# Inputs scaled by the norm once, and fourteen of eighteen projection units evacuated by ScalarE instead of VectorE

## The chip, the cores and the metric

The kernel runs on all 8 cores of one Trainium2 chip. Every core runs the same program on its own slice of the work; the cores do not talk to each other. The metric is device time in microseconds (us) of the slowest core.

## The reference, cut to what matters

One inference step of a two-layer hybrid encoder in float32, for a prompt of 512 tokens and 8 sample streams of 16 tokens. Layer 0 projects the normed input to 18 tiles of 128 columns; 14 tiles feed an RWKV-7 mixer, 4 feed a diagonal state-space mixer (S5). Layer 1 is attention. Both layers end in a squared-ReLU MLP. The part that the change touches is this:

```
def rms_norm(x, g):
    y = x * rsqrt(mean(x * x, axis=-1, keepdims=True) + RMS_EPS)
    return y * g

def ab_layer(x, g_norm, p, ...):
    z = rms_norm(x, g_norm) @ p['w_in']            # D_MODEL 1024 -> 14 * 128 + 4 * 128 columns
    oa = rwkv7_mix(z[..., :A_COLS], ...)           # token shift, low ranks, chunked recurrence
    ob = s5_mix(z[..., A_COLS:], ...)              # B u, associative scan, Re(C h) + D u, GELU, GLU
    return x + concatenate([oa, ob]) @ p['w_out'], ...
```

The factor rsqrt(mean(x*x)) belongs to the token and not to the channel. It can therefore be applied to the products z or to the inputs x; the result is the same.

## The kernel before, in words

Each core holds T = 528 tokens (512 of the prompt up to its own chunk, 16 of its sample stream), stored transposed: 128 channels on the partitions, tokens along the row, KT = 8 such tiles. ScalarE makes `XNB` = x times the norm's gain, 8 tiles of 128x528 (`norm_high`). TensorE starts to multiply these at once, before the norm itself is known. VectorE sums the squares, TensorE adds over channels, ScalarE takes the root, VectorE the reciprocal: `RSTD`, 128x528.

The input projection is cut into 18 units of 128 output columns (`IN_TILES` gives the order), two to a weight slot of 1 MB. A unit is two spans of 264 tokens, each in a PSUM bank of its own, with 8 matmuls each; the five `SHORT_TILES` need only the last 146 tokens, one span. From unit 4 on, units use banks 0 and 1 or 2 and 3 in turn, so unit u can start only when unit u − 2 has been evacuated (`unit_evac`, counted in order). `evac_in(u)` on VectorE multiplies the products by `RSTD` on the way out of PSUM, into `Z` (RWKV tiles) or `UF` (the four S5 tiles, units 2 to 5).

The S5 mixer runs beside the projection. On TensorE its steps are put between the matmuls of later units at fixed places (`S5_AT`: for example the first end states after the first matmul of unit 8, the first kernel within the second half of unit 8, the first outputs in unit 11, the third end states in unit 12). Every engine runs its instructions strictly in the order written out by hand, with semaphores between engines; what a wait holds up is everything that stands behind it on the same engine.

- ScalarE (`in_stage` at line 1343): `u_out(a)` issues the store of the S5 input tile a to DRAM, `u_in(a)` waits for that store and issues 8 transfers that read it back in another layout; ScalarE's queue issues these itself. Between them: `inputs_apart`, `transposed_powers`, `ends` (copies for S5), the GELU pieces, and the first RWKV steps.
- VectorE (`in_stage` at line 2000): S5 tables (`tables`, `inputs`, `turns`), powers, states, and the evacuations at fixed places in between.
- SyncE: loads the weight slots of the projection (`load_in`), then the first slots of the dense part (`load_slot`), and the Toeplitz blocks of S5 by way of DRAM (`toeplitz`).

After unit 17 TensorE goes on to the RWKV recurrence (`front(0)`): it transposes tokens (`by_token`), ScalarE copies them out (`tiles`, line 1496), VectorE masks the Gram blocks (`tile_gm`). The dense part follows, with its weights streamed by SyncE.

Of the kernel before, what the change touches and what calls it, by code (L numbers as in the profile page):

```python
# [7 lines left out]
ACT = mybir.ActivationFunctionType  # L8
AX = mybir.AxisListType

P = 128
# [4 lines left out]
HALF = T // 2  # L16
NPAIR = 4
# [77 lines left out]
def hybrid_step(nc, xT, w, wd, prm, cst, shift, w2a2, g2, wglu, bc5, h05, s0, ckT, cv, cko, cvo,  # L95
                y, o_shift, o_srw, o_prw, o_s5p, o_s5s, o_kv, o_ck, o_cv):
    with ExitStack() as ctx:
        def sb(name, shape, dt=F32, c=ctx):
            return c.enter_context(nc.sbuf_tensor(name, shape, dt))
# [50 lines left out]
        sb("PAD5", [P, KT * T])  # L150
# [62 lines left out]
        in_ring = [WR[:, 0], WR[:, 1], EX[:, :]] + [WB[:, i] for i in range(4)] + [RB[:, 3], WR[:, 1]]  # L213
        ring = ([EX[:, :], WB[:, 1], WB[:, 2], WB[:, 3], WR[:, 1], XF[:, 0:SLOT], XF[:, SLOT:2 * SLOT], WB[:, 0], WR[:, 0]]
# [47 lines left out]
        def in_spans(tile):  # L262

            return [(0, T - SHORT, T)] if tile in SHORT_TILES else [(0, 0, HALF), (1, HALF, T)]
# [116 lines left out]
        def _(sp):  # L381
# [33 lines left out]
            for n in range(2, N_IN - 1):  # L415
                load_in(n)
# [4 lines left out]
            load_slot(0)  # L421
            toeplitz(0)
            sp.wait_ge(unit_done, 10)
            load_slot(1)
            toeplitz(1)
            sp.wait_ge(unit_done, 12)
            load_slot(2)
            toeplitz(2)
            sp.wait_ge(unit_done, 14)
            load_slot(3)  # L430
            toeplitz(3)
# [35 lines left out]
        def _(pe):  # L467
# [33 lines left out]
            def slot(i, first=None, between=None):  # L501
# [3 lines left out]
                for j in range(2):  # L505
# [8 lines left out]
                    spans = in_spans(IN_TILES[2 * i + j])  # L514
                    for h, lo, hi in spans:
                        out = PS[:, bank + h, 0:hi - lo]
                        for k in range(KT):
                            last = mm(out, wt[:, k, wc], XNB[:, k, lo:hi], start=(k == 0), stop=(k == KT - 1))  # L518
# [714 lines left out]
        def _(act):  # L1233
# [108 lines left out]

            def in_stage():
# [4 lines left out]
                u_in(1)  # L1348
                u_out(2)
                inputs_apart(0)  # L1350
                transposed_powers(0)
                u_in(2)
                u_out(3)
                ends(0)
                u_in(3)
                inputs_apart(1)
                transposed_powers(1)
                ends(1)
                inputs_apart(2)
                gelu_square(0)  # L1360
                gelu_tanh(0)
                transposed_powers(2)
                ends(2)
                inputs_apart(3)
                gelu_square(1)
                gelu_tanh(1)
                transposed_powers(3)
                ends(3)
                act.dma_start(W2[:, :], w2a2).then_inc(lowrank_in, 16)
                gelu_square(2)  # L1370
                gelu_tanh(2)
                act.wait_ge(hs_ready, 4)
                mix_shift(12, TL[:, 0])
                mix_shift(4, RKV[:, 1])
                low_ranks()
                mix_shift(8, RKV[:, 2])
                low_rank(0, 0)
# [6 lines left out]
                mix_shift(13, TL[:, 1], D0)  # L1384
                gelu_square(3)
                gelu_tanh(3)

# [611 lines left out]

# [521 lines left out]
```

## Time and profile before

| | |
|---|---|
| median of 3 runs | 594.36 us (593.56 to 602.43) |
| the profiled execution | 601.24 us |
| span of its slowest core (core 6) | 599.4 us |
| busy share of the span: TensorE, VectorE, ScalarE | 92%, 44%, 27% |
| spans of all cores | 591.8 to 599.4 us |

The span runs from the first to the last instruction of a core. Times in the rows count from its start. Busy TensorE says only that matmuls were in flight. A timeline merges like instructions that follow each other into one row; a long matmul counts as two records. In brackets stands the idle time ahead of the row and what ended it. A name with a small q (ACTq, SPq) is an engine's own queue, which issues transfers.

### The profile page before, as it was taken

The page shows a single profiled execution, that of the slowest core. Times are in us where ns is not written, and L with a number is a line of the kernel's source. Part 1 is how long each engine was busy: PE and PEld are TensorE (multiplying, and loading weights), DVE is VectorE, ACT ScalarE, POOL GpSimd, SP SyncE. Part 2 cuts the span into 40 slices and gives each one's busy share as a digit, 9 for nine tenths or more (in the row PEclk, how much of TensorE's full clock was granted, in tenths as well). Part 3 has the DMA queues.
Part 4 walks back from the last instruction along what each step waited for, and adds up shares of the span by engine and source line. Part 5 has one row for each costly group of instructions (what it writes and reads, how often), then busy time and mean ns, then how long its engine had stood idle before and what let it go on. Part 6 is the DMA issues. An engine that isn't in the chain of part 4 may idle for free.

```text
span 599.4 us, 20193 instructions; the slowest of 8 cores (591.8 to 599.4 us)
## 1 busy us (share of the span) xinstructions
PE 548.8 (92%) x9212; PEld 496.9 (83%) x9212; DVE 263.1 (44%) x812; ACT 163.2 (27%) x411; POOL 1.6 (0%) x6
## 2 busy tenths in 40 slices
PE   4999696999999989899999999999998898878898
PEld 3888585776788877778789999999997798878898
DVE  2666989985667676674432111100005821111000
ACT  4500112115466555635422111100001431111000
POOL 0000000000000000000000000000000000000000
PEclk9999999799999999999999999999999878777788
DMA  8998433031111000000099999998777749999800
GB/s 211 315 317 255 70 71 104 37 114 43 28 18 47 3 5 5 5 4 4 6 291 325 339 342 337 337 320 301 262 267 260 245 153 317 311 306 293 250 11 10
DMA packets 35252, 104.02 MB, mean 174 GB/s; under 512 B 18144, under 2 KB 21568, under 8 KB 24032
## 3 DMA queue, kind: packets, MB, share of 16 engines
q1 hardware_dynamic: 25952, 98.07, 51.3%
q10 hardware_dynamic: 9152, 4.64, 3.5%
q8 instruction: 72, 1.18, 0.8%
q14 instruction: 12, 0.10, 0.1%
q0 software_dynamic: 64, 0.03, 0.0%
HBM read 100.16 MB, written 2.80 MB: 172 GB/s over the span
## 4 chain that ended last, share of the span: by engine, by line
PE 73%; DVE 8%; DMA 7%; issue 4%; ACT 3%; ACTq 2%; SPq 2%; DVEq 0%
PE PS L1089 24%; PE PS L1091 17%; PE PS L518 8%; DMA u_rows<-UF 4%; PE PS L811 3%; ACTq L1276 2%; DMA CS<-in_cst 2%; PE PS L830 2%; PE PS L1024 2%; PE PS L735 2%; PE PS L832 1%; SPq L387 1%; PE PS L592 1%; PE PS L709 1%; PE PS L1103 1%
## 5 line engine op out<-in xcount | busy, mean ns | idle before, releaser
L2269 DVE TENSOR_TENSOR XR<-PS,XR 128x144 f32<-128x144 f32 (+1 forms) x32 | 8.6, 275 | 122.0 <-PE PS L1089 66.9
L2278 DVE SCALAR_TENSOR_TENSOR H<-PS,RSTD 128x144 f32<-128x144 f32 (+1 forms) x64 | 17.6, 275 | 93.5 <-PE PS L1089 49.6
L1574 ACT ACTIVATE H<-H 128x144 f32<-128x144 f32 (+1 forms) x64 | 19.0, 296 | 94.6 <-DVE H L2278 94.5
L518 PE MATMUL PS<-XNB,WB 128*128 128x264 f32 (+1 forms) x192 | 44.2, 383 | 0.0
L518 PEld LDWEIGHTS PS<-XNB,WB 128*128 128x128 f32 x192 | 34.9, 203 | 6.2 <-issue 0.6
L518 PE MATMUL PS<-XNB,WR 128*128 128x264 f32 x128 | 31.9, 401 | 0.0
L1564 ACT ACTIVATE XG<-XR,PR 128x144 f32<-128x144 f32 (+1 forms) x24 | 9.5, 395 | 77.8 <-DVE XR L2269 77.6
L518 PEld LDWEIGHTS PS<-XNB,WR 128*128 128x128 f32 x128 | 24.1, 193 | 4.6 <-DVE Z L1667 0.3
L1425 ACT ACTIVATE TT<-PS 128x512 f32<-128x512 f32 (+1 forms) x40 | 20.4, 553 | 17.1 <-PE PS L832 16.8
L811 PE MATMUL PS<-TT,GM 64*64 64x64 f32 x640 | 23.5, 222 | 1.4 <-DVE TT L2128 1.4
L1091 PE MATMUL PS<-H,RB 128*64 128x80 f32 x448 | 20.7, 266 | 2.7 <-issue 2.7
L811 PEld LDWEIGHTS PS<-TT,GM 64*64 64x64 f32 x640 | 20.5, 134 | 2.8 <-DVE TT L2128 1.9
L832 PE MATMUL PS<-TT,XM 64*64 64x64 f32 x640 | 22.7, 220 | 0.1
L1091 PEld LDWEIGHTS PS<-H,RB 128*64 128x64 f32 x448 | 20.1, 165 | 3.0 <-issue 3.0
L1091 PE MATMUL PS<-XG,RB 128*64 128x80 f32 x448 | 19.0, 250 | 2.1 <-issue 2.1
L1089 PE MATMUL PS<-XG,WB 128*128 128x144 f32 x160 | 20.9, 293 | 0.0
L1089 PEld LDWEIGHTS PS<-XG,WB 128*128 128x128 f32 x160 | 20.7, 197 | 0.2
L832 PEld LDWEIGHTS PS<-TT,XM 64*64 64x64 f32 x640 | 20.2, 135 | 0.7 <-DVE XM L2117 0.7
L495 PE MATMUL PS<-XNB,WR 128*128 128x264 f32 (+1 forms) x48 | 13.8, 455 | 7.7 <-DMA WR<-in_w 6.2
L1091 PEld LDWEIGHTS PS<-XG,RB 128*64 128x64 f32 x448 | 18.2, 151 | 3.0 <-issue 2.8
L1089 PE MATMUL PS<-XG,RB 128*128 128x144 f32 x160 | 20.1, 286 | 0.0
L1089 PE MATMUL PS<-H,WB 128*128 128x144 f32 x160 | 20.1, 286 | 0.0
(439 smaller groups left out, 1192.3 us busy)
## 6 DMA issues: line engine op xcount, KB each, us to landing
WB<-in_wd SPq DMA_DIRECT2D x24, 1024.0 KB, 8.1
RB<-in_wd SPq DMA_DIRECT2D x24, 1024.0 KB, 8.7
WR<-in_wd SPq DMA_DIRECT2D x12, 1024.0 KB, 8.6
XF<-in_wd SPq DMA_DIRECT2D x12, 1024.0 KB, 10.2
EX<-in_wd SPq DMA_DIRECT2D x6, 1024.0 KB, 7.2
WB<-in_w SPq DMA_DIRECT2D x4, 1024.0 KB, 19.8
XF<-in_xT SPq DMA_DIRECT2D x8, 264.0 KB, 8.2
WR<-in_w SPq DMA_DIRECT2D x2, 1024.0 KB, 12.7
```

The lines of the kernel that those rows point to most:

```text
L495: last = mm(PS[:, 2 * j + h, 0:hi - lo], wt[:, k, j * P:(j + 1) * P], XNB[:, k, lo:hi], start=(k == 0), stop=(k == KT - 1))
L518: last = mm(out, wt[:, k, wc], XNB[:, k, lo:hi], start=(k == 0), stop=(k == KT - 1))
L735: last = tr(PS[0:n, b, a * P:(a + 1) * P], x[:, cols], IDN)
L811: last = mm(PS[half(c), BANK[g], at:at + 64], GM[far, g, u % 2, 0, u // 2], TT[far, g, 1, u], start=True, stop=True)
L830: mm(PS[half(1 - c), BANK[g] + 1, cols], TT[half(c), g, 0, u], XM[half(c), g, u], start=True, stop=True)
L832: last = mm(PS[half(c), BANK[g], cols], XM[half(c), g, u], TT[half(c), g, 0, u], start=True, stop=True)
L1024: return mm(PS[:, j, 0:ND], wt, XA[:, k], start=(k == AB_ORDER[0]), stop=(k == LAST_K))
L1089: return mm(out, wt, x, start=first, stop=last)
L1091: ins = mm(out[half(c)], wt[:, half(c)], x, start=first, stop=last)
L1425: last = fn(TT[:, g, 0:n].rearrange("p a u k -> p a (u k)"), PS[:, BANK[g]:BANK[g] + n, 0:256], ACT.Copy)
L1574: fn(H[:, i, 0:n_cols], H[:, i, 0:n_cols], ACT.Square).then_inc(h_ready, 1)
L2278: stt(H[:, i, 0:n_cols], PS[:, bank, 0:n_cols], 0.0, RD[:, 0:n_cols], ALU.max, M).then_inc(tile_evac, 1)
```

## The change

A second input buffer `XN2` takes the place of an unused one. VectorE fills it with `XNB` times `RSTD`, 8 products of 128x528, between its evacuations 0, 1 and 2. Units 4 to 17 multiply `XN2`, in spans of 256 and 272 tokens. Their products are final, so `evac_in` moves to ScalarE for them, as plain copies, each at a place of its own in ScalarE's order; VectorE keeps units 0 to 3. Weight slot 7 can no longer lie where `XN2` now is; it takes the place of slot 2 and is loaded after unit 5. The first four dense slots change places, and their loads are issued one step later.

```
 ...
+EVEN = NP_TOK // 2
 ...
         with ExitStack() as c1:
             RB = sb("RB", [P, 4, SLOT], F32, c1)
         XNB = sb("XNB", [P, KT, T])
-        sb("PAD5", [P, KT * T])
+        XN2 = sb("XN2", [P, KT, T])
         with ExitStack() as c3:
             Z = sb("Z", [P, A_TILES, ZW], F32, c3)
             UF = sb("UF", [P, 4, L5, NC5], F32, c3)
 ...
             QS = sb("QS", [P, KT, ST], F32, c7)
             SM = sb("SM", [P, 2, 5, 5], F32, c7)
             XO = sb("XO", [P, KT, NO], F32, c7)
-        in_ring = [WR[:, 0], WR[:, 1], EX[:, :]] + [WB[:, i] for i in range(4)] + [RB[:, 3], WR[:, 1]]
-        ring = ([EX[:, :], WB[:, 1], WB[:, 2], WB[:, 3], WR[:, 1], XF[:, 0:SLOT], XF[:, SLOT:2 * SLOT], WB[:, 0], WR[:, 0]]
+        in_ring = [WR[:, 0], WR[:, 1], EX[:, :]] + [WB[:, i] for i in range(4)] + [EX[:, :], WR[:, 1]]
+        ring = ([WB[:, 1], WB[:, 2], WB[:, 3], EX[:, :], WR[:, 1], XF[:, 0:SLOT], XF[:, SLOT:2 * SLOT], WB[:, 0], WR[:, 0]]
                 + [RB[:, i] for i in range(4)])
         X = XF[:, 0:KT * T].rearrange("p (k t) -> p k t", k=KT)
 ...
         FOURTHS = [slice(32 * c, 32 * c + 32) for c in range(4)]
-        def in_spans(tile):
-
-            return [(0, T - SHORT, T)] if tile in SHORT_TILES else [(0, 0, HALF), (1, HALF, T)]
+        def in_spans(tile, at=HALF):
+
+            return [(0, T - SHORT, T)] if tile in SHORT_TILES else [(0, 0, at), (1, at, T)]
         def sem(name):
             return ctx.enter_context(nc.semaphore(name))
 ...
             for k in range(KT):
                 sp.wait_ge(x_in[k], 16)
-            for n in range(2, N_IN - 1):
+            for n in range(2, N_IN - 2):
                 load_in(n)
             sp.wait_ge(unit_done, 4)
             load_in(N_IN - 1)
             sp.dma_start(WG, wglu).then_inc(glu_w_in, 16)
             sp.wait_ge(unit_done, 6)
-            load_slot(0)
+            load_in(N_IN - 2)
             toeplitz(0)
             sp.wait_ge(unit_done, 10)
-            load_slot(1)
+            load_slot(0)
             toeplitz(1)
             sp.wait_ge(unit_done, 12)
-            load_slot(2)
+            load_slot(1)
             toeplitz(2)
             sp.wait_ge(unit_done, 14)
+            load_slot(2)
+            toeplitz(3)
+            sp.wait_ge(unit_done, 16)
             load_slot(3)
-            toeplitz(3)
             for a in range(4):
                 sp.wait_ge(g_out, a + 1)
                 sp.dma_start(YD[a], YO[:, a]).then_inc(gd_out, 16)
 ...
                     if bank == 4:
                         pe.wait_ge(rms_ready, 1)
                     wc = slice(j * P, (j + 1) * P)
-                    spans = in_spans(IN_TILES[2 * i + j])
+                    x = XNB if i == 1 else XN2
+                    spans = in_spans(IN_TILES[2 * i + j], HALF if i == 1 else EVEN)
                     for h, lo, hi in spans:
                         out = PS[:, bank + h, 0:hi - lo]
                         for k in range(KT):
-                            last = mm(out, wt[:, k, wc], XNB[:, k, lo:hi], start=(k == 0), stop=(k == KT - 1))
+                            if i == 2 and j == 0 and h == 0:
+                                pe.wait_ge(xn_ready, KT + k + 1)
+                            last = mm(out, wt[:, k, wc], x[:, k, lo:hi], start=(k == 0), stop=(k == KT - 1))
                             if h == len(spans) - 1 and k == KT - 1:
                                 last.then_inc(unit_done, 1)
                             if between:
 ...
                 o(fn(TL[:, 1, 0:ND], TL[:, 1, 0:ND], ACT.Tanh, scale=0.5))
                 fn(TL[:, 1, 0:ND], TL[:, 1, 0:ND], ACT.Copy, bias=0.5, scale=0.5).then_inc(lora_act, 1)
+            def evac_in(u):
+
+                act.wait_ge(unit_done, u + 1)
+                tile, bank = IN_TILES[u], 2 * (u % 2)
+                ps, low = PS[:, bank:bank + 2, 0:EVEN], PS[:, bank + 1, EVEN:T - EVEN]
+                if tile in SHORT_TILES:
+                    n = SHORT - ST
+                    fn(Z[:, tile, 1 + NP_TOK - n:1 + NP_TOK], PS[:, bank, 0:n], ACT.Copy)
+                    last = fn(Z[:, tile, 2 + NP_TOK:ZW], PS[:, bank, n:SHORT], ACT.Copy)
+                elif tile < A_TILES:
+                    fn(Z[:, tile, 1:1 + NP_TOK].rearrange("p (h t) -> p h t", h=2), ps, ACT.Copy)
+                    last = fn(Z[:, tile, 2 + NP_TOK:ZW], low, ACT.Copy)
+                else:
+                    uf = UF[:, tile - A_TILES]
+                    fn(uf[:, :, 0:NCP].rearrange("p t (h c) -> p h t c", h=2), ps.rearrange("p h (c t) -> p h t c", t=L5), ACT.Copy)
+                    last = fn(uf[:, :, NCP:NC5], low.rearrange("p (c t) -> p t c", t=L5), ACT.Copy)
+                last.then_inc(unit_evac, 1)
+
             def in_stage():
                 u_out(0)
                 u_in(0)
                 u_out(1)
                 u_in(1)
+                evac_in(4)
                 u_out(2)
+                evac_in(5)
+                u_out(3)
+                evac_in(6)
                 inputs_apart(0)
                 transposed_powers(0)
                 u_in(2)
-                u_out(3)
+                evac_in(7)
                 ends(0)
                 u_in(3)
+                evac_in(8)
                 inputs_apart(1)
+                evac_in(9)
                 transposed_powers(1)
                 ends(1)
+                evac_in(10)
                 inputs_apart(2)
                 gelu_square(0)
+                evac_in(11)
                 gelu_tanh(0)
                 transposed_powers(2)
                 ends(2)
+                evac_in(12)
                 inputs_apart(3)
                 gelu_square(1)
+                evac_in(13)
                 gelu_tanh(1)
                 transposed_powers(3)
+                evac_in(14)
                 ends(3)
                 act.dma_start(W2[:, :], w2a2).then_inc(lowrank_in, 16)
                 gelu_square(2)
+                evac_in(15)
                 gelu_tanh(2)
                 act.wait_ge(hs_ready, 4)
                 mix_shift(12, TL[:, 0])
+                act.wait_ge(unit_evac, 16)
                 mix_shift(4, RKV[:, 1])
                 low_ranks()
                 mix_shift(8, RKV[:, 2])
+                evac_in(16)
                 low_rank(0, 0)
                 rate_in(0)
                 mix_shift(0, RKV[:, 0], D0)
 ...
                 decays(0)
                 kk_root(0)
                 mix_shift(13, TL[:, 1], D0)
+                evac_in(17)
                 gelu_square(3)
                 gelu_tanh(3)
+                act.wait_ge(unit_evac, 2 * N_IN)
             def glu(j):
                 act.wait_ge(glu_done, j + 1)
 ...
                 dve.wait_ge(ln_sum, 3 * p + 3)
                 tt(XA[:, p], PS[:, ln_bank(p), 0:ND], LC(p), M).then_inc(ab_out, 1)
+            def normed(lo, hi):
+                for k in range(lo, hi):
+                    tt(XN2[:, k], XNB[:, k], RSTD, M).then_inc(xn_ready, 1)
+
             def in_stage(steps):
                 tables, inputs, turns = steps, s5_inputs(), s5_turns()
 ...
                 next(tables)
                 next(tables)
                 evac_in(0)
+                normed(0, 4)
+                evac_in(1)
+                normed(4, KT)
                 next(turns)
+                evac_in(2)
                 next(tables)
-                evac_in(1)
-                evac_in(2)
                 next(inputs)
                 evac_in(3)
                 next(inputs)
-                evac_in(4)
                 next(turns)
                 next(turns)
                 next(turns)
                 s5_powers(0)
-                evac_in(5)
-                evac_in(6)
                 s5_outs(0)
-                evac_in(7)
-                s5_powers(1)
                 next(turns)
                 next(turns)
                 next(turns)
+                s5_powers(1)
                 dve.wait_ge(ud_out[1], 16)
                 dve.wait_ge(ud_out[2], 16)
                 o(v.memset(RHO[:, :, :, 0:1], 0.0))
                 for hs in HSS:
                     o(v.memset(hs, 0.0))
-                evac_in(8)
                 s5_kernel(0)
                 s5_states(0)
-                evac_in(9)
                 s5_outs(1)
                 s5_powers(2)
-                evac_in(10)
                 s5_kernel(1)
                 s5_states(1)
-                evac_in(11)
                 gelu_arg(0)
                 s5_outs(2)
                 gelu_out(0)
                 s5_powers(3)
-                evac_in(12)
                 s5_states(2)
-                evac_in(13)
                 s5_kernel(2)
                 gelu_arg(1)
                 s5_outs(3)
                 gelu_out(1)
-                evac_in(14)
                 s5_states(3)
-                evac_in(15)
                 s5_kernel(3)
                 gelu_arg(2)
                 gelu_out(2)
 ...
                 dve.wait_ge(unit_evac, 2 * N_IN - 2)
                 last_columns(0, 10)
                 mix_in(3, 8, RKV[:, 2]).then_inc(mixed, 1)
-                evac_in(16)
                 decay_sums(0)
                 mix_in(4, 0, RKV[:, 0], D0).then_inc(r_mixed, 1)
                 rates(0)
 ...
                 removals(0).then_inc(feat_ready, 1)
                 gelu_arg(3)
                 gelu_out(3)
-                evac_in(17)
             def tile_gm(p, g):
 ...
```

## Rows read from the trace of the kernel before

**Rows 1.** Timeline of TensorE: start, us, engine, line, operation, count, idle before.

```profile
37.58 14.40 PE L518 MATMUL PS<-XNB,EX 128*128 128x264 f32 x64
51.82 7.53 PE L518 MATMUL PS<-XNB,WB 128*128 128x264 f32 x34
...
64.55 1.16 PE L545 MATMUL PS<-XF,M 128*64 128x66 f32 x32 [2.14 <-ACT M L1291]
...
72.42 0.67 PE L556 MATMUL PS<-XF 128*32 128x128 f32 x16 [2.51 <-ACT UF L1312]
...
91.41 0.27 PE L571 MATMUL PS<-UF,XF 128*32 128x36 f32 x8 [2.00 <-DMA XF<-g_rows]
...
105.48 2.03 PE L545 MATMUL PS<-XF,M 128*64 128x66 f32 x32 [4.03 <-ACT M L1291]
```

**Rows 2.** Chain that ended last, in order of time: start, us, what.

```profile
34.81 0.55 DVE UF L1672
35.38 8.65 DMA u_rows<-UF
...
49.14 9.13 DMA u_rows<-UF
...
62.18 3.32 DMA u_rows<-UF
```

**Rows 3.** Timeline of ScalarE, 44 to 63 us.

```profile
44.14 4.96 ACTq L1276 DMA_DIRECT2D XF<-u_rows  x8
...
58.28 3.86 ACTq L1276 DMA_DIRECT2D XF<-u_rows  x8
...
62.67 0.63 ACT L1300 ACTIVATE XF<-BB 64x128 f32<-64x128 f32 x2 [38.43 <-issue]
```

**Rows 4.** Timeline of VectorE, 29 to 50 us.

```profile
29.50 0.43 DVE L1665 TENSOR_TENSOR Z<-PS,RSTD 128x264 f32<-128x264 f32 x1
...
32.84 0.23 DVE L1687 TENSOR_TENSOR TM<-PW 128x64 f32<-128x64 f32 x1
...
33.90 0.29 DVE L1662 TENSOR_TENSOR Z<-PS,RSTD 128x130 f32<-128x130 f32 x1
...
48.77 0.69 DVE L1786 TENSOR_TENSOR TM<-PW,BB 128x512 f32<-128x512 f32 x1
49.38 0.68 DVE L1787 TENSOR_TENSOR TM<-PW,BB 128x512 f32<-128x512 f32 x1
```

**Rows 5.** Groups by line, 25 to 165 us: count, busy us, mean ns, idle before.

```profile
L1291 ACT ACTIVATE M<-PS 128x512 f32<-128x512 f32 x8 | 4.3, 593 | 2.1 <-PE PS L534 2.1
...
L1665 DVE TENSOR_TENSOR Z<-PS,RSTD 128x264 f32<-128x264 f32 x9 | 3.9, 433 | 11.9 <-PE PS L518 11.8
```

**Rows 6.** Transfers issued by SyncE at 38.1 and 52.0: size, us to landing.

```profile
WR<-in_wglu SPq DMA_DIRECT2D x1, 1024.0 KB, 16.9
...
EX<-in_wd SPq DMA_DIRECT2D x1, 1024.0 KB, 7.2
```

**Rows 7.** Busy us by engine in stretches, then granted TensorE clock, DMA share, GB/s.

```profile
70.00:75.00 5.00, 2.58 (x23) 2.01 (x24) 4.90 (x11) 0.97 (x3) 0.00 (x0) 0.89 0.41 81
75.00:80.00 5.00, 5.00 (x26) 4.34 (x25) 3.63 (x12) 0.61 (x2) 0.00 (x0) 0.77 0.46 69
...
105.00:110.00 5.00, 4.52 (x38) 3.91 (x39) 4.93 (x9) 1.42 (x4) 0.00 (x0) 0.50 0.24 98
```

**Rows 8.** Timelines of ScalarE and TensorE around the end of the stage.

```profile
156.09 1.28 ACT L1330 ACT_TABLE_LOAD   x1
...
160.39 0.59 ACT L1496 ACTIVATE TOK<-PS 16x512 f32<-16x512 f32 x1 [2.46 <-PE PS L735]
...
159.75 0.27 PE L735 MATMUL PS<-CS,BETA 128*16 128x128 f32 x1
...
161.69 0.27 PE L735 MATMUL PS<-CS,BETA 128*128 128x128 f32 x1
```

More of the change, by code:

```diff
@@ L16 @@
 HALF = T // 2
+EVEN = NP_TOK // 2
 NPAIR = 4
@@ L212, in hybrid_step @@
             XO = sb("XO", [P, KT, NO], F32, c7)
[L213 to L214 removed]
+        in_ring = [WR[:, 0], WR[:, 1], EX[:, :]] + [WB[:, i] for i in range(4)] + [EX[:, :], WR[:, 1]]
+        ring = ([WB[:, 1], WB[:, 2], WB[:, 3], EX[:, :], WR[:, 1], XF[:, 0:SLOT], XF[:, SLOT:2 * SLOT], WB[:, 0], WR[:, 0]]
                 + [RB[:, i] for i in range(4)])
@@ L414, in _ @@
                 sp.wait_ge(x_in[k], 16)
-            for n in range(2, N_IN - 1):
+            for n in range(2, N_IN - 2):
                 load_in(n)
@@ L513, in slot @@
                     wc = slice(j * P, (j + 1) * P)
-                    spans = in_spans(IN_TILES[2 * i + j])
+                    x = XNB if i == 1 else XN2
+                    spans = in_spans(IN_TILES[2 * i + j], HALF if i == 1 else EVEN)
                     for h, lo, hi in spans:
@@ L517, in slot @@
                         for k in range(KT):
-                            last = mm(out, wt[:, k, wc], XNB[:, k, lo:hi], start=(k == 0), stop=(k == KT - 1))
+                            if i == 2 and j == 0 and h == 0:
+                                pe.wait_ge(xn_ready, KT + k + 1)
+                            last = mm(out, wt[:, k, wc], x[:, k, lo:hi], start=(k == 0), stop=(k == KT - 1))
                             if h == len(spans) - 1 and k == KT - 1:
@@ L1341, in gate_rank, with evac_in @@
                 fn(TL[:, 1, 0:ND], TL[:, 1, 0:ND], ACT.Copy, bias=0.5, scale=0.5).then_inc(lora_act, 1)
+            def evac_in(u):
+                act.wait_ge(unit_done, u + 1)
+                tile, bank = IN_TILES[u], 2 * (u % 2)
+                ps, low = PS[:, bank:bank + 2, 0:EVEN], PS[:, bank + 1, EVEN:T - EVEN]
+                if tile in SHORT_TILES:
+                    n = SHORT - ST
+                    fn(Z[:, tile, 1 + NP_TOK - n:1 + NP_TOK], PS[:, bank, 0:n], ACT.Copy)
+                    last = fn(Z[:, tile, 2 + NP_TOK:ZW], PS[:, bank, n:SHORT], ACT.Copy)
+                elif tile < A_TILES:
+                    fn(Z[:, tile, 1:1 + NP_TOK].rearrange("p (h t) -> p h t", h=2), ps, ACT.Copy)
+                    last = fn(Z[:, tile, 2 + NP_TOK:ZW], low, ACT.Copy)
+                else:
+                    uf = UF[:, tile - A_TILES]
+                    fn(uf[:, :, 0:NCP].rearrange("p t (h c) -> p h t c", h=2), ps.rearrange("p h (c t) -> p h t c", t=L5), ACT.Copy)
+                    last = fn(uf[:, :, NCP:NC5], low.rearrange("p (c t) -> p t c", t=L5), ACT.Copy)
+                last.then_inc(unit_evac, 1)
             def in_stage():
@@ L1998, in finish_5, with normed @@
                 tt(XA[:, p], PS[:, ln_bank(p), 0:ND], LC(p), M).then_inc(ab_out, 1)
+            def normed(lo, hi):
+                for k in range(lo, hi):
+                    tt(XN2[:, k], XNB[:, k], RSTD, M).then_inc(xn_ready, 1)
             def in_stage(steps):
```

56 lines of the change are left out of this document (31 added, 25 removed).

## The prediction

> **What bounds the kernel now.** The profiled execution took 601.24 us (span 599.4); the three plain runs have a median of 594.36. My sum is a difference within the profiled execution, and I carry it to the median unchanged. The table of busy time comes first: TensorE is busy 92% of the span, VectorE 44%, ScalarE 27%. The edit lies in the first 165 us, so I read that stretch engine by engine. There TensorE runs units 4 and 5 without a gap from 37.6 and goes straight on to unit 6 at 51.8 [rows 1]. Its waits come afterwards: 2.14 us before the S5 end states, 2.51 before the first S5 kernel, 2.00 before the first S5 output, 4.03 before the third set of end states. No wait names the evacuation of a unit. The reader should see from this that TensorE is not short of free banks before the change.
>
> The chain of waits gives the other thread [rows 2]. The second half of unit 2's evacuation on VectorE (34.81) releases the first u store; that store takes 8.65 us, the second 9.13, and only the third is fast, 3.32. ScalarE issues all of them and stands in its queue for each: the reading back of u takes it from 44.14 to 49.10, then from 58.28 to 62.14, and its first computation after the norm starts at 62.67, after 38.43 us that end in nothing but its own queue [rows 3]. That idle time costs nothing today, for nobody else waits for ScalarE before about 62.
>
> **The change, part by part.**
>
> *Eight multiplies on VectorE.* Two neighbouring 128x512 products of SBUF tiles start 0.61 us apart [rows 4]; for 528 columns that is 0.63, so eight take 5.0 us. They stand between evacuations 0 and 2, the first four behind evacuation 0, which starts at 29.50. The table step from 32.84 to unit 1's evacuation at 33.90, 1.06 us, now follows evacuation 2 instead of preceding it. So the first u store is issued 5.0 − 1.06 = 3.9 us later, at 39.3. The eight inputs are complete at about 35.5, before unit 4 needs them at 37.6: no cost on TensorE, with 2 us of cover.
>
> *Evacuations 4 to 17 on ScalarE.* A 128x512 copy out of PSUM costs ScalarE 0.59 us [rows 5]; with the short second copy I take 0.8 per full unit. On VectorE the first halves of nine such evacuations cost 3.9 us [rows 5]; with second halves and the u units I put the fourteen that move at some 10 us, twice what the multiplies cost. What matters is the place. Evacuation 4 stands behind the second reading back of u, and unit 6 needs unit 4's bank. So I follow ScalarE: store 0 at 39.3; ScalarE goes on at 39.3 + 8.75 (issue to the next instruction in [rows 2, 3]) = 48.0; eight issues of 4.96 in all, 53.0; store 1 lands 5.5 later, 58.5; eight issues of 3.86, 62.4; evacuation 4, 0.8: 63.2. Unit 6 then starts at 63.2 instead of 51.8: **+11.4 us** in which TensorE has nothing else in its order.
>
> The 5.5 us for store 1 is the soft number. Its bounds are 3.32 (store 2, beside an almost empty queue) and 9.13 (store 1 today). Today it flies beside the rest of the gate weights, which land at 38.1 + 16.9 = 55.0, and the first dense slot, issued at 52.0 and landed 7.2 later [rows 6]. After the change one megabyte less was queued ahead, so the gate weights should be in some 3 us earlier, about 51.7, and only the eighth slot, issued at 52, is beside the store until 57 to 58. I take a landing near that end. With the bounds evacuation 4 ends at 61.0 or 66.8.
>
> The Trainium skill (DMA: Bandwidth & Descriptors, Queues, rings and completion order) says that each DMA engine alternates between the queues that have work, packet by packet. By that one load beside the store shares with it as fully as several would, so store 1 would be nearer to today's time and the sum about 3.6 us higher, an estimate of 604.5.
>
> *The clock after the stall.* After the 4.03 us wait the granted clock was 0.50 (the lower level, 1.2 GHz) for all of 105 to 110 [rows 7], which costs half of those 5 us. I take the same 2.5 us after a wait of 11 us: **+2.5**, between 0 and 3.
>
> *What the delay swallows.* From unit 6 on TensorE is late, while u, the tables and the S5 powers no longer are. The waits of 2.14, 2.51 and 2.00 go [rows 1], because their releasers (the copy of the transposed powers, the first end states, the Toeplitz store) move back by less than TensorE does: **−6.65**. ScalarE still has to reach the first end states behind the third reading back of u, with about a microsecond to spare. The slow clock of 70 to 80 (0.89 and 0.77 granted [rows 7], 5 × 0.11 + 5 × 0.23 = 1.7) belongs to those waits: **−1.7**. From the second S5 kernel on the 4.03 us wait stays. It is the chain kernel, VectorE's states, tanh, transposed powers, end states at 105.48, which begins with TensorE itself; only unit 11's evacuation leaves it, 0.29 and a short one: **−0.4**. Up to unit 17 I find each bank free ahead of its need, as the evacuation of a unit has the next unit to hide under; the tightest is unit 10, about 1 us, whose bank waits for an evacuation behind the fourth reading back.
>
> *The end of the stage.* Evacuation 17 now stands ahead of the last GELU square and tanh on ScalarE, which today run before unit 17 has ended at 159.75: table load at 156.09 [rows 8]. After unit 17 ScalarE does 0.8 of evacuation, 0.3 of square, waits for VectorE's 0.3 while it loads its table (1.28), then 0.3 of tanh; the first token copy starts about 2.75 after unit 17, where it stood at 160.39, 0.65 after. Its 0.6 us done, the third token transposes start 3.35 after unit 17 instead of 1.94 (161.69): **+1.4**, between 0.5 and 2.1. VectorE's last GELU step comes before its Gram masks and is late by about as much; the two lie side by side.
>
> *SyncE.* Slot 7 is loaded once unit 5 is done (about 52) instead of at 22, and is used by unit 14 past 115: nothing. The dense slots 0 to 3 are issued later, the Toeplitz store 3 ahead of slot 3: their readers come long after, or earlier than today. TensorE's columns are the same (256 + 272 against 264 + 264).
>
> Sum: 11.4 + 2.5 − 6.65 − 1.7 − 0.4 + 1.4 = +6.5 us. **601 us** (607.7 for an execution like the profiled one).
>
> **Rivals.**
>
> *A: slower by more, through ScalarE's queue.* Store 1 takes 9.13 again, so unit 6 starts at 66.8 (+15.0), clock 3.0, and reading back u costs 5 us each time, so unit 10's bank comes some 2.4 us late; end 2.1: 15.0 + 3.0 + 2.4 − 8.35 − 0.4 + 2.1 = +13.7, 608 us. For it: both stores that run beside weights take about 9 today. Against it: the queue is shorter. It decides from evacuation 4 later than about 65.
>
> *B: faster, because the u stores come through unhindered.* If both take 3.4 and the reading back 3.86 each, evacuation 4 ends at 39.3 + 3.4 + 3.86 + 3.4 + 3.86 + 0.8 = 54.6; unit 6 is 2.8 late, the clock stays up, and the swallowed 8.35 us remain: 2.8 − 8.35 − 0.4 + 1.4 = −4.5, 590 us. It decides from evacuation 4 earlier than about 58. Against it: weights are on the queue until at least 51.7, and the first store is in the thick of them.
>
> *C: the delay is absorbed entirely.* VectorE, freed of ten microseconds, gets so far ahead that the 4.03 us wait goes as well: 6.5 − 4.0 = +2.5, 597 us. Against it: that chain starts at TensorE's own second kernel.
>
> *D: nothing moves*, if VectorE's waits for units were what TensorE waits for in the end. Then the relief of VectorE and the multiplies cancel, 594 us; no wait of TensorE in [rows 1] supports it.
>
> **Numbers.** Forecast (598 to 605) 0.60; A 0.14; C 0.12; B 0.09; D 0.05. About 2% (12 us) is what a measurement of this kernel tells from no change. Faster by over 2% would need more than B gives: 0.03. Slower by over 2% is most of A: 0.12. Within: 0.85. The range from 594 to 606.5 takes in the forecast with its bounds, C, D and the lower edge of A, and leaves out B and most of A.
>
> **What would show it.** In the changed profile: the first u store issued near 39; TensorE idle before unit 6 for about 11 us, released by ScalarE's copy of unit 4; the granted clock at the lower level shortly after; none of the first three S5 waits; the 4 us wait before the third end states still there; and the first token copy about 2.7 us behind unit 17. The prediction is wrong if unit 6 starts before 58 or after 67, if another unit waits for its bank for more than 2 us, or if the 4 us wait is gone.

## The result, and the profile after

**Slower.** The changed kernel took 609.09 us (median of 6 runs, 605.30 to 611.33), the kernel before 597.13 (6 runs, 593.56 to 602.43) on the same chip: a ratio of 1.0185, with a 95% interval of 1.0122 to 1.0248. That is slower clear of the noise; whether by more than 2% stays open. The forecast was +6.5 us; the ratio is worth 11.0 us on 597.13, the two medians differ by 12.0. The profiled execution after took 609.83 us (span 608.0, slowest core 5). In some executions the cores of one die run at a lower clock and take longer: the ratios here leave those out, and marks read from such an execution are medians of the other die's four cores.

The head of the page shows what to expect of averages. TensorE's share fell from 92% to 90%, VectorE's from 44% to 43%, and ScalarE's rose from 27% to 28%: fourteen evacuations changed engine, and the table of busy time hardly says so.

```profile
span 608.0 us, 20192 instructions; the slowest of 8 cores (596.5 to 608.0 us)
PE 546.2 (90%) x9212; PEld 493.9 (81%) x9212; DVE 258.8 (43%) x784; ACT 170.5 (28%) x439; POOL 1.6 (0%) x6
```

The timeline of TensorE on core 5 (start, us, engine, line, operation, count; in brackets the idle time ahead and its releaser) answers to [rows 1]:

```profile
36.80 14.40 PE L524 MATMUL PS<-XN,EX 128*128 128x256 f32 x64
62.72 10.05 PE L524 MATMUL PS<-XN,WB 128*128 128x256 f32 x34 [11.51 <-ACT UF L1364]
...
96.27 0.27 PE L577 MATMUL PS<-UF,XF 128*32 128x36 f32 x8
...
110.14 2.03 PE L551 MATMUL PS<-XF,M 128*64 128x66 f32 x32 [3.90 <-ACT M L1297]
```

Units 4 and 5 run as before; then TensorE stands for 11.51 us until ScalarE has copied unit 4 out (9.5 to 12.8 on the eight cores). The three waits before the first S5 output have gone: that row, at 96.27, has no bracket. The wait of about 4 us before the third end states is still there.

The chain that ended last, in order of time, shows where the 11.5 us come from; it answers to [rows 2]:

```profile
37.93 0.54 DVE UF L1712
...
38.49 8.60 DMA u_rows<-UF
...
51.15 7.00 DMA u_rows<-UF
...
61.90 0.60 ACT UF L1363
62.50 0.09 ACT UF L1364
62.58 0.14 issue
```

Two stores of u and two readings back now lie between VectorE's evacuation and TensorE's unit 6. On ScalarE's own timeline the copy of unit 4, ready since the end of unit 4 at about 44, is the first computation behind those transfers. The idle time ahead of it ended in nothing but ScalarE's queue, as in [rows 3], but now TensorE stands behind it:

```profile
58.17 3.68 ACTq L1282 DMA_DIRECT2D XF<-u_rows  x8
61.90 0.60 ACT L1363 ACTIVATE UF<-PS 128x512 f32<-128x512 f32 x1 [38.43 <-issue]
```

The end of the stage, first ScalarE and then TensorE, answers to [rows 8]:

```profile
165.07 0.60 ACT L1359 ACTIVATE Z<-PS 128x512 f32<-128x512 f32 x1 [7.51 <-PE PS L524]
...
165.94 1.28 ACT L1336 ACT_TABLE_LOAD   x1
...
167.47 1.05 ACT L1536 ACTIVATE TOK<-PS 16x512 f32<-16x512 f32 x2
...
164.87 0.27 PE L741 MATMUL PS<-CS,BETA 128*16 128x128 f32 x1
...
168.09 0.33 PE L741 MATMUL PS<-CS,BETA 128*128 128x128 f32 x1 [1.11 <-ACT TOK L1536]
```

The copy of unit 17 stands ahead of the last GELU, and the table load, which ran under unit 17 before, now follows it. The third token transposes come 3.22 us after the first ones (168.09 − 164.87) instead of 1.94.

There is one wait that the prediction did not speak of. TensorE stands for the input load of the residual sum, and SyncE's queue shows why:

```profile
195.47 0.33 PE L916 MATMUL PS<-S,GS 64*64 64x64 f32 x4 [2.87 <-DMA XR<-in_xT]
...
145.51 22.79 SPq L437 DMA_DIRECT2D y_rows<-YO x4
170.15 19.08 SPq L442 DMA_DIRECT2D YF<-y_rows  x32
189.27 0.64 SPq L443 DMA_DIRECT2D XR<-in_xT  x1
```

The load stands in SyncE's order behind 32 transfers that relay y, and those wait for the store of the last y, which waits for the last GELU. Before the change SyncE issued this load at 181.23 (core 6).

**One page is one core.** The page shows the slowest core. To compare the kernels I read four marks on all eight cores of each profiled execution. They are the first transposes of S5 powers, the first S5 output, the first token transposes, and the first product that needs that input load. Medians over the cores:

| kernel | powers | first S5 output | first tokens | input needed |
|---|---|---|---|---|
| before | 58.2 | 87.8 | 156.8 | 184.3 |
| changed | 72.6 | 96.3 | 164.5 | 194.3 |
| difference | +14.4 | +8.5 | +7.7 | +10.1 |

Both kernels do the same work after the last mark, and +10.1 there is close to the 11 us of the runs. It does not follow that the two profiled executions differ by as much: behind that mark the median core still took 412.7 us before, at a mean granted clock of 0.935, and 406.6 after, at 0.958, so that the spans differ by 4.7 us on the median core and by 8.6 on the slowest. I read the change from the marks, which lie ahead of that stretch. The first S5 output before the change came at 86.4 to 88.1 on five cores and at 89.5 to 91.4 on three; core 6, on which the sum was made, is the 91.41. The rows of core 1 before the change show the difference to [rows 1]:

```profile
65.14 1.16 PE L545 MATMUL PS<-XF,M 128*64 128x66 f32 x32 [3.94 <-ACT M L1291]
93.53 1.09 PE L518 MATMUL PS<-XNB,WB 128*128 128x264 f32 x2 [1.46 <-DVE Z L1667]
102.99 1.25 PE L545 MATMUL PS<-XF,M 128*64 128x66 f32 x32 [2.22 <-ACT M L1291]
```

Up to the first S5 output core 1 waits 3.94 us where core 6 waits 2.14 + 2.51 + 2.00 = 6.65. Its unit 6 had started 1.2 us earlier as well (50.61 against 51.82). It had less for the delay to swallow.

### The profile page after: what moved, and what is told of

It is laid out like the page before. It is cut to its first block, busy times and chain, and to the rows that moved or that the text cites. A ratio compares the mean times of both kernels' runs of the same rounds, so it can differ in the third digit from the quotient of the medians.

```text
span 608.0 us, 20192 instructions; the slowest of 8 cores (596.5 to 608.0 us)
## 1 busy us (share of the span) xinstructions
PE 546.2 (90%) x9212; PEld 493.9 (81%) x9212; DVE 258.8 (43%) x784; ACT 170.5 (28%) x439; POOL 1.6 (0%) x6
## 4 chain that ended last, share of the span: by engine, by line
PE 69%; DVE 9%; DMA 7%; SPq 5%; issue 5%; ACT 3%; ACTq 1%; DVEq 0%
PE PS L1095 23%; PE PS L1097 17%; PE PS L524 10%; SPq L442 3%; DMA u_rows<-UF 3%; PE PS L817 2%; DMA CS<-in_cst 2%; PE PS L1030 2%; PE PS L836 1%; PE PS L741 1%; ACTq L1282 1%; PE PS L715 1%; DMA XR<-in_xT 1%; PE PS L1109 1%; PE PS L838 1%
## 5 line engine op out<-in xcount | busy, mean ns | idle before, releaser
L524 PE MATMUL PS<-XN,WB 128*128 128x256 f32 (+2 forms) x192 | 44.7, 386 | 11.5 <-ACT UF L1364 11.5
L524 PEld LDWEIGHTS PS<-XN,WB 128*128 128x128 f32 x192 | 35.2, 205 | 18.1 <-issue 12.5
L524 PE MATMUL PS<-XN,EX 128*128 128x256 f32 (+1 forms) x128 | 30.7, 391 | 0.0
L524 PEld LDWEIGHTS PS<-XN,EX 128*128 128x128 f32 x128 | 23.7, 190 | 4.1 <-issue 0.2
L817 PE MATMUL PS<-TT,GM 64*64 64x64 f32 x640 | 24.8, 229 | 1.4 <-DVE TT L2160 1.4
L817 PEld LDWEIGHTS PS<-TT,GM 64*64 64x64 f32 x640 | 21.8, 141 | 2.8 <-DVE TT L2160 1.9
L1097 PE MATMUL PS<-XG,WB 128*64 128x80 f32 x448 | 20.2, 256 | 1.0 <-issue 1.0
L1097 PEld LDWEIGHTS PS<-XG,WB 128*64 128x64 f32 x448 | 19.2, 156 | 2.2 <-issue 2.1
L1097 PE MATMUL PS<-H,RB 128*64 128x80 f32 x448 | 19.2, 257 | 0.9 <-issue 0.9
## 6 DMA issues: line engine op xcount, KB each, us to landing
WR<-in_w SPq DMA_DIRECT2D x2, 1024.0 KB, 10.6
```

Of the source, the lines that this page charges most:

```text
L524: last = mm(out, wt[:, k, wc], x[:, k, lo:hi], start=(k == 0), stop=(k == KT - 1))
L817: last = mm(PS[half(c), BANK[g], at:at + 64], GM[far, g, u % 2, 0, u // 2], TT[far, g, 1, u], start=True, stop=True)
L1097: ins = mm(out[half(c)], wt[:, half(c)], x, start=first, stop=last)
```

## The experiments

Two theories stood at the start. **Q**: the loss is the place of two evacuations in ScalarE's order (unit 4 behind a reading back, unit 17 ahead of the last GELU). **W**: the loss is the work, eight products more and slower copies on an engine that also issues transfers. The runs came in three batches on three chips: copies first, GELU first, both orders and the wait alone (median of the kernel before: 612.31); cushion, input load, earlier store and the first run with all mended (600.91); products alone and the second run with all mended (605.17). Ratios are always to the kernel before on the same chip.

**The copies first.** Undoes the front half of Q and nothing else:

```
                 u_out(1)
-                u_in(1)
                 evac_in(4)
-                u_out(2)
                 evac_in(5)
+                u_in(1)
+                u_out(2)
                 u_out(3)
```

> The changed kernel with ScalarE's copies of units 4 and 5 moved ahead of the second reading back of u (they then stand right behind the issue of the second u store, at about 51.5 us, when unit 4 has long been done and unit 5 is just done). Nothing else differs. Theory Q (the order of ScalarE's queue): TensorE's wait ahead of unit 6, 9.5 to 11.5 us in the changed kernel, falls under 1.5 us, the first S5 outputs go back from 96 to about 88 to 90 us, and 7 to 8 of the some 11 us come back: about 1.005 of the kernel before (600 us). Theory W (the work itself: ScalarE's copies, the second input buffer or the other places of the weight slots cost the time wherever they stand): the wait goes but less than 3 us come back, 1.015 or more.

Measured: 0.9996 (0.9956 to 1.0035). The first S5 output came at 88.2, which is 8.1 us ahead of the changed kernel. Moving two copies ahead of one reading back takes back the whole front delay; unit 6 still waits 1.7 us (median) for unit 4's bank. The products and the copies themselves are all still there, so W cannot carry the front.

**The last GELU first.** Undoes the other half:

```
-                evac_in(17)
                 gelu_square(3)
                 gelu_tanh(3)
+                evac_in(17)
```

> The changed kernel with ScalarE's copy of unit 17 moved behind the last GELU square and tanh, as those stood before the change. Theory Q: the first token copy no longer waits for the table load, the last rows of the S5 output leave about 8 us earlier, SyncE's 32 transfers and the input load behind them end earlier, and TensorE's wait of up to 3 us for that load is gone: 3 to 4 us come back, about 1.012. Theory W: no change, 1.0185. The wait ahead of unit 6 stays as it is in both.

Measured: 1.0104 (1.0048 to 1.0159). From the first token transposes to the product that needs the input load it took 26.3 us, as in the kernel before (26.3), against 29.5 in the changed one. So this one place costs 3.2 us, more than twice the 1.4 of the forecast, because it holds back the last y, and the input load with it. The front delay is untouched (first S5 output at 95.5).

**Both orders.** The two edits together.

> Both moves of ScalarE's copies together. Theory Q: the sum of both, 0.995 to 1.003 of the kernel before; the whole loss was the place of three copies in ScalarE's queue, and the relief of VectorE is worth next to nothing. Theory W: 1.012 or more. A third possibility, G: the relief of VectorE is a gain that was masked, then it is faster than before by 1% or more.

Measured: 0.9963 (0.9927 to 0.9998); marks 88.4, 156.5 and 183.9 against 87.8, 156.8 and 184.3 before. The changed work in another order costs nothing on balance, with the relief of VectorE counted in. Theory W falls.

**The wait alone.** The kernel before, with TensorE held ahead of unit 6 until ScalarE has issued the second reading back (a small copy behind it signals):

```
+                if i == 3:
+                    pe.wait_ge(u_read, 1)
 ...
                 u_in(1)
+                fn(KN[:, 18:19], prm_col("eps"), ACT.Copy).then_inc(u_read, 1)
```

> The kernel before, all else as it was (VectorE evacuates, one input buffer), with one wait more: unit 6 on TensorE waits until ScalarE has issued the second reading back of u, which ended at 62 us. A small copy of one column on ScalarE carries the signal. Theory Q: a wait of about 10 us ahead of unit 6, of which the later waits swallow 2 to 4 on a typical core, and the lower clock adds 1 to 3; the end of the stage is not touched: +6 to +8 us, 1.010 to 1.013. If nearly all of it were swallowed, as the sum of the prediction had it for the profiled core (8.35 of it), it would be +3 to +5, 1.005 to 1.008. Theory W: the wait alone is swallowed, under 1.004.

Measured: 1.0164 (1.0118 to 1.0209), above the range that I expected. TensorE's stall on core 0 is the same 11.6 us. On cores 6 and 7 it is only 2.5 and 4.7, as units 4 and 5 took 17.11 us there instead of 14.40; still, unit 6 starts at 62.2 by median, close to the 62.9 of the changed kernel. But the first S5 output came at 101.5, 13.7 us later than before instead of 8.5. VectorE's timeline on core 0 says why:

```profile
71.20 0.43 DVE L1669 TENSOR_TENSOR Z<-PS,RSTD 128x264 f32<-128x264 f32 x1 [18.72 <-PE PS L521]
```

VectorE's evacuation of unit 6 stands ahead of its S5 outputs and powers, so VectorE stood still for 18.72 us and did that work after the stall. On every core TensorE then waits 4.6 us more, at 87 to 91, for VectorE's evacuation of a unit. In the changed kernel the evacuations are not in VectorE's order, and it works through the stall (busy for 4.83 of the 5 us from 55 to 60 on core 5).

**The wait with a cushion.** The same wait, with VectorE's evacuations of units 6 and 7 moved behind its first S5 outputs and three table turns:

```
                 evac_in(5)
-                evac_in(6)
                 s5_outs(0)
-                evac_in(7)
-                s5_powers(1)
                 next(turns)
                 next(turns)
                 next(turns)
+                evac_in(6)
+                evac_in(7)
+                s5_powers(1)
```

> The kernel before with unit 6 held until ScalarE has issued the second reading back of u, as in the run with the wait alone, but with VectorE's evacuations 6 and 7 moved behind the first S5 outputs and the three table turns, so that VectorE works through the stall instead of waiting for unit 6. Theory: the wait alone cost more than the changed kernel (first S5 output 13.7 us later instead of 8.5) because VectorE stood still behind unit 6; with the cushion the first S5 output comes at 96 to 97 and the ratio is 1.008 to 1.013. Rival: the extra cost has another cause and the ratio stays at 1.016.

Measured on core 0, TensorE:

```profile
63.05 10.55 PE L521 MATMUL PS<-XNB,WB 128*128 128x264 f32 x34 [12.70 <-issue]
97.10 0.27 PE L574 MATMUL PS<-UF,XF 128*32 128x36 f32 x8
```

The stall is 12.70 us on this core, and the first S5 output comes 34 us after its end, at 97.10. The wait alone gave 101.16 on its core 0 after a stall of 11.59. By medians the stretch from the start of unit 6 to the first S5 output takes 33.4 us, as it does in the changed kernel (33.4), against 39.3 with the wait alone: what VectorE can do during the stall is worth 5.9 us. So the kernel before, given this one wait and an order in which VectorE works through it, pays behind the stall what the changed kernel pays. The first S5 output comes at 94.6, earlier than the 96 to 97 expected, partly because unit 6 starts at 61.5 here. No ratio stands for this run, as too few of its timings can be compared.

**The input load first.** The changed kernel with one line of SyncE moved ahead of the y stores:

```
+            sp.dma_start(XR[:, :, :], xT[:, :, D0:T]).then_inc(xr_in, 16)
             for a in range(4):
                 sp.wait_ge(g_out, a + 1)
 ...
-            sp.dma_start(XR[:, :, :], xT[:, :, D0:T]).then_inc(xr_in, 16)
```

> The changed kernel with one line moved on SyncE: the load of the next inputs stands ahead of the y stores instead of behind the 32 relayout transfers. Theory: the extra step at the end of the stage is a load queued behind transfers that wait for the last GELU, and TensorE's wait of 2.87 us ahead of the first dense product goes; time 0 to 3 us below the changed kernel, ratio to the kernel before 1.013 to 1.018. Rival: the wait stays or is taken over by another transfer, ratio 1.0185, the changed kernel's own. The stall ahead of unit 6 stays 10 to 12 us in both.

Measured: 1.0158 (1.0069 to 1.0247), which alone would not separate the two cases. The trace does: the wait is gone on all eight cores. From the first token transposes to that product it now takes 27.56 us on each of them, against a median of 29.53 in the changed kernel. The load behind the relay cost 2.0 us. What is left above 26.31 before, 1.25, is the order of unit 17's copy and the table load.

**The store earlier.** The changed kernel with all eight products behind evacuation 2:

```
                 evac_in(0)
-                normed(0, 4)
                 evac_in(1)
-                normed(4, KT)
+                evac_in(2)
+                normed(0, KT)
                 next(turns)
-                evac_in(2)
                 next(tables)
```

> The changed kernel with all eight products behind evacuation 2 on VectorE, so that the first u store is issued some 5 us earlier (near 33 or 34 instead of 38.5), with ScalarE's order untouched. Theory: the stall ahead of unit 6 is the sum of store, reading back, store, reading back, and moves with its first term: 11.5 becomes 5 to 7, unless the second store then lies deeper among the weights (up to 4 us longer, stall 8 to 10). Total 3 to 7 us below the changed kernel, ratio 1.007 to 1.014. Rival: the products late for unit 4 cost TensorE as much as is won, ratio 1.018.

Measured: 1.0109 (1.0005 to 1.0214, from two timings). TensorE on core 0:

```profile
57.17 10.02 PE L524 MATMUL PS<-XN,WB 128*128 128x256 f32 x34 [6.10 <-ACT UF L1364]
```

The first store is issued at 31.5 (median) instead of 38.8, and the stall ahead of unit 6 is 5.9 to 7.8 us instead of 9.5 to 12.8. The first S5 output moves with it, from 96.3 to 91.2. Of the 7.3 us that the store was earlier, 5.1 arrive at unit 6 (57.8 against 62.9). The first store now took 11.1 us instead of 8.7 to the reading back, the second 4.4 instead of 6.8, which cancel; the two readings back took 5.3 and 4.5 instead of 4.0 and 3.7, which is the 2.2 lost. The stall is the sum of the transfers ahead of it, as the working had it.

**The products alone.** The kernel before with the eight products (unused) and SyncE's moves, and every evacuation still on VectorE, so TensorE reads the unscaled inputs:

```
                 evac_in(0)
-                next(turns)
-                next(tables)
+                normed(0, 4)
                 evac_in(1)
+                normed(4, KT)
+                next(turns)
                 evac_in(2)
+                next(tables)
```

> The kernel before with SyncE's moves and the eight products on VectorE as in the changed kernel (the first u store so some 4 us later), but the products unused: TensorE reads the unscaled inputs, and VectorE evacuates every unit as before. Theory (ScalarE's queue is what costs): ScalarE is not waited for before 62, so 4 us later there and 5.0 us more of VectorE's time cost the first S5 output 2 to 5 us, with no stall ahead of unit 6; ratio 1.003 to 1.008. Rival: the products and the later stores by themselves make most of the loss, ratio 1.012 or more.

Measured: 0.9989 (0.9954 to 1.0024); first S5 output at 87.4 against 87.8. My expectation of 2 to 5 us missed. ScalarE's timeline on core 0 shows what it left out:

```profile
38.10 0.35 ACTq L1268 DMA_DIRECT2D u_rows<-UF  x1
46.17 4.00 ACTq L1278 DMA_DIRECT2D XF<-u_rows  x8
50.21 0.44 ACTq L1268 DMA_DIRECT2D u_rows<-UF  x1
56.74 3.69 ACTq L1278 DMA_DIRECT2D XF<-u_rows  x8
```

The stores are issued 3.4 us later (median 38.5 against 35.1) and take less: from issue to the reading back 8.3 us instead of 9.4, then 6.9 instead of 9.5. The second reading back starts at 57.9 where it started at 58.8, by medians. The lost start is paid back by shorter flights, with one megabyte less queued ahead. VectorE's five microseconds of products lie in idle time that it had there: on core 0 it waited for TensorE 3.37 and 5.33 us before, between 28 and 60, and 3.64 in all in this run, 5.06 less.

**All mended.** ScalarE's copies of units 4 to 6 ahead of the second reading back, the third and fourth reading back later too, unit 17's copy behind the last GELU, the products behind evacuation 2, and the input load ahead of the y stores:

```
                 u_out(1)
-                u_in(1)
                 evac_in(4)
                 u_out(2)
                 evac_in(5)
                 u_out(3)
                 evac_in(6)
                 inputs_apart(0)
                 transposed_powers(0)
-                u_in(2)
+                u_in(1)
                 evac_in(7)
                 ends(0)
-                u_in(3)
+                u_in(2)
                 evac_in(8)
                 inputs_apart(1)
                 evac_in(9)
                 transposed_powers(1)
                 ends(1)
+                u_in(3)
```

> The changed kernel with ScalarE's evacuations 4 and 5 ahead of the second and third reading back of u, evacuation 17 behind the last GELU, the eight products behind evacuation 2, and the input load ahead of the y stores. Theory: with no queue in the way only VectorE's relief is left, and the first S5 output comes 2 to 4 us earlier than in the kernel before; ratio 0.985 to 0.996. Rival: the kernel before is bound by TensorE's own columns there and nothing is won, ratio 0.998 to 1.003.

Its timings gave no ratio, so the same kernel was timed again.

> The kernel with all four orders mended, timed again against the kernel before. Its trace of the first run has the first S5 output at 84.8 on the median of its undisturbed cores and the first token transposes at 150.4, 3 and 6.4 us ahead of the kernel before (87.8 and 156.8), and TensorE with no wait but the one of 3.9 us between 50 and 115. Theory: those 6 us reach the end, ratio 0.985 to 0.993. Rival: the lead is given back in the dense products, where the granted clock falls to 0.81 for some stretch, ratio 0.995 to 1.003.

Measured: 0.9879 (0.9834 to 0.9925), 596.85 us against 605.17: faster than the kernel before, and the best version here. (The 84.8 and 150.4 in the expectation above are not the marks used here: in that first run the first S5 output came at 81.9 and the first token transposes at 149.9.) TensorE on core 0 of the second run:

```profile
81.71 0.27 PE L577 MATMUL PS<-UF,XF 128*32 128x36 f32 x8
...
95.57 2.03 PE L551 MATMUL PS<-XF,M 128*64 128x66 f32 x32 [3.90 <-ACT M L1297]
```

No unit waits for its bank any more, and on none of the eight cores does a bracket stand on TensorE between 30 us and the first S5 output. The marks are 81.6, 149.7 and 176.6: the lead of 6.1 us at the first S5 output has grown to 7.7 at the input load, and the ratio is worth 7.3 us on 605.17. So the same change is worth 1.2% once the orders are mended. Against both orders alone (88.4, 156.5, 183.9) unit 6 starts at 50.6 instead of 54.2, and the stretch from there to the first S5 output takes 31.0 us instead of 33.6. The two kernels differ in the earlier store, the later readings back and the input load, and were not timed on one chip: how the gain divides among these and VectorE's relief stays open.

## Why the prediction was wrong, point by point

The sign was right, and so was the cause of the loss. The forecast of +6.5 us was too small by 4 to 5.5 (10.6 by the marks, 11.0 by the ratio, 12.0 by the medians), and the 609.09 lies above the range. Two steps failed: the 8.35 us that the delay was to swallow, which one core has and the median core has not, and the input load in SyncE's queue, which the sum did not count at all. The base has a part in the number too: the three runs shown had a median of 594.36, the six runs beside the changed kernel 597.13.

- **Eight multiplies: held.** Four take 2.55 us (2.5 forecast) and the first store is issued at 38.49 (39.3). That they cost nothing by themselves was shown by the products alone.
- **The stall ahead of unit 6: held.** Forecast 11.4 us from 51.8 to 63.2; on the profiled core unit 6 starts at 62.72 after 11.51 us. The copies first shows it to be the order of ScalarE's queue, and the earlier store shows it to be the sum of the transfers. That the sum fits so well is partly luck. Store 1 took 5.2 to 7.4 us, median 6.8, against the 5.5 that I chose; but it was issued at 51.15 on core 5, not at 53.0, as the first store was issued 0.8 us earlier and the first reading back took 3.9 us instead of 4.96. What held is the landing: 58.15 against 58.5, beside the one load that was left (`EX<-in_w`, 51.24 to 57.97).

The Trainium skill (DMA: Bandwidth & Descriptors, Queues, rings and completion order) would have had store 1 near 9.1, an estimate, as each DMA engine alternates between the queues that have work. The median of 6.8 lies between that and my choice: beside one load the store took longer than I chose, as by the rule, but 2.3 us less than the estimate.

- **The clock after the stall: held, +2.5.** The windows of core 5 (stretch, busy time of the engines, then the granted clock) show it:

```profile
60.00:65.00 5.00, 2.28 (x6) 1.87 (x7) 3.40 (x6) 1.35 (x4) 0.00 (x0) 0.50 0.60 130
65.00:70.00 5.00, 5.00 (x18) 4.14 (x17) 0.00 (x0) 0.00 (x0) 0.00 (x0) 0.73 0.09 24
70.00:75.00 5.00, 5.00 (x34) 4.57 (x34) 1.26 (x3) 2.25 (x6) 0.00 (x0) 1.00 0.03 6
```

At 0.50 (the lower level, 1.2 GHz) for 2.28 us and at 0.73 for 5.00, half a rate and 0.27 are lost: 1.14 + 1.35 = 2.5. Over the stretch from unit 6 to the first S5 output it is 2.3 by medians: 33.4 us in the changed kernel, and 31.04 on each of the eight cores of the second run with all mended, where no wait stands in that stretch and the granted clock is 1.00.

- **What the delay swallows: this step failed.** It took off 6.65 us of waits and 1.7 of slow clock. On the changed kernel's side it was exact: those waits are gone, and the first S5 output, 5.55 us behind 91.41 in the forecast and so at 97.0, came at 96.27. But the 91.41 was one core, and the last of the eight: the median is 87.75. The others had less to swallow. Before the change the stretch from unit 6 to the first S5 output took 39.59 us on core 6 and 36.87 by median; over the 31.04 that is 8.55 us of waits and slow clock on core 6, near the 8.35, and 5.83 on the median core. With a stall of 12.05 by medians (unit 6 from 50.84 to 62.89) the delay is 12.05 + 2.34 − 5.83 = 8.56. The metric is the slowest core, but which core that is changes from run to run, and a stall that strikes all eight is paid by each. This is 3.0 us of the miss (8.5 − 5.55), 2.5 of it from the swallowed term.
- **The 4 us wait: held.** 3.90 before the third end states. By the first tokens the kernel had won back 1.15 us (core by core, first S5 output to first tokens: 69.28 before, 68.13 after), against the 0.4 forecast. Core 1's rows above show a likely source, a wait of 1.46 us for VectorE's evacuation of a unit. Seven of the eight cores have that wait before the change (0.98 to 2.12) and none after; core 6 has not, so that the prediction's sentence that no wait of TensorE names an evacuation holds for core 6 and not for the kernel.
- **The end of the stage: the named part held, and one was missed.** The token transposes come 1.28 us later by the profiled cores, forecast 1.4. What I missed is SyncE. I named its moved loads and wrote that they cost nothing, but not the load that the edit does not touch: it stands behind the relay of y, and so behind the last GELU that I had just made late. It cost 2.0 us.

In sum, by medians of the stretches: 8.5 − 1.15 + 3.2 = 10.6 where the forecast had 5.55 − 0.4 + 1.4 = 6.55. The copies first alone took back the front 8.1, the last GELU first the 3.2.

**The rivals.** A (608 us) had nearly the time but not the mechanism: it needed unit 6 after about 65, and it started at 60.4 to 64.0. B (the stores unhindered) fell with store 0 at 8.6 us. C fell with the 3.90 us wait. D fell with the stall. The chance of 0.12 for slower by over 2% covers part of the interval measured.

## What to carry to other kernels

Before an operation moves to another engine, write down what stands ahead of it in that engine's order: an issue that waits for a transfer holds back everything behind it, and an engine that is 27% busy can be the late one. Size the waits that a delay may swallow on all cores, not on the one that the page shows. And follow a late step into queues that the diff leaves alone, since the load that was hurt at the end stands in a line of SyncE that the change never touched.

## What the runs showed that I had not expected

- A store issued 3.4 us later was not later at its end (57.9 against 58.8 for the second reading back), and one issued 7.3 us earlier let unit 6 start only 5.1 us earlier (medians 57.8 and 62.9). In four kernels the first store, issued at 31.5, 35.1, 38.5 and 38.8, took 11.1, 9.4, 8.3 and 8.7 us to its reading back: the earlier it was issued among the queued weight loads, the longer it took, save for the last two, which were issued close together. (The second of the four, the kernel before, has one megabyte more queued.)
- With unit 6 held to about the same time (62.2 and 62.9 by medians) the first S5 output came 13.7 us late where VectorE's order put a wait on TensorE first, and 8.5 where it did not; with the cushion, and unit 6 at 61.5, it was 6.8. The Trainium skill (Perfetto Trace Analysis, Tensor Engine Instruction (MATMUL, LD_WEIGHTS)) says that VectorE and ScalarE run their instructions strictly first in, first out; the 18.72 us of VectorE and the 38.43 us of ScalarE, with unit 4 ready for its copy from about 44, agree.
- The stretch from unit 6 to the first S5 output is 31.04 us on all eight cores once no wait stands in it. Before the change it was 35.9 to 39.6: the eight cores run one program, but which of its waits they meet differs by core.
